# Splitting the decay multiply between two engines, and reordering the down projection, in a two-layer hybrid encoder

## The chip, the cores and the metric

The kernel runs on one core of a Trainium2 chip. Its engines are TensorE (matmuls, PE in the rows), VectorE (DVE), ScalarE (ACT), GpSimd (POOL) and SyncE (SP), which here only issues DMAs. Each runs its own list of instructions in order, and they wait for one another through semaphores. The metric is the device time of one execution in microseconds. The kernel before takes 1369.73 us (median of three, 1369.59 to 1369.93).

## The reference, cut to what matters

Two layers over 512 prompt rows and 32 sample rows of width 1024, in float32. Each layer projects the normalised rows, runs retention, gated linear attention (GLA) and band attention side by side, projects back, and then applies an MLP of width 4096:

```python
def gla_chunk(S, q, k, v, log_f):
    b = jnp.cumsum(log_f, axis=1)
    diff = b[:, :, None] - b[:, None, :]
    w = jnp.where(mask, jnp.exp(jnp.where(mask, diff, 0.0)), 0.0)
    scores = jnp.sum(q[:, :, None] * k[:, None, :] * w, axis=-1)
    ...
def channel_mix(h, n2, w_up_l, w_down_l):
    u = rmsnorm(h, n2) @ w_up_l
    return (jnp.square(jax.nn.relu(u)) @ w_down_l).astype(h.dtype)
```

## The kernel before

**Units.** Rows lie in the free dimension (T = 544), features in the 128 partitions. A weight unit is 128 x 1024 numbers and yields 128 output features. Full float32 precision is kept by splitting each operand into a high part (ScalarE's copy, `whi`, `xhi`, `zhi`) and the rest (VectorE's subtraction, `wlo`, `xlo`, `zlo`); a plain unit is 8 input tiles (kc) x 2 halves of the rows x 3 products = 48 matmuls of 272 columns (`products`, line 1685 in the rows). `whi` and `wlo` have two buffers each, so unit n+2 is split (`split`, L539, and `rest`, L984) only when unit n is done. Its PSUM bank pair is also that of unit n, so it must have been read out.

**The MLP.** Four groups per layer. A group makes 1024 hidden features from eight up units by a faster matrix scheme (`product`, in pairs), squares them into `zhi` and `zlo` (two last tiles by `last_rest_z`, L1526), and then runs eight down units, D0 to D7 here (`down + m` in the code). D0 and D1 are interleaved so that TensorE has work while the last tiles (kc 6 and 7) are made. After each down unit VectorE multiplies PSUM by r2, the squared norm factor, into `sq` (`scaled`, L1550, which frees the bank), and GpSimd adds `sq` to `h` (L504). r2 is made once per layer by a scaling and two reciprocals (L1591, L1596), from a sum that GpSimd reduces over the partitions. In layer 0's last group, ScalarE also makes the next layer's `xhi` and squares after each add (`next_x`, between two splits, L542 and L548), and VectorE `xlo` (L989) and the sum of squares (L1006).

**The levels.** GLA's scores within a chunk of 64 are made by halving: at six levels H = 32, 16, ..., 1, VectorE subtracts a reference from the cumulated gate (`level_x`, L1106), ScalarE takes exponentials of both sides (`level_f`, L707), VectorE multiplies the lower side by k and the upper by q (`level_qk`, L1120, one instruction of 128 x 1088, two of 128 x 512 at H = 32), TensorE multiplies the two (`QK`), and VectorE copies the result into `Pm` and `Ps` by a mask (L1206, L1211). F and QK have two buffers each. The first scores, of the diagonal, are read out at L1166 and L1170. The order of all engines is written out by slots (half units) in tables; a level's work on TensorE lies between pieces of projection units.

What TensorE waits for ahead of a plain unit:

```python
pe.wait_ge(sems["w_lo"], unit + 1)
...
pe.wait_ge(sems["unit_read"], unit - 1)
```

## Time and profile before

| | us |
|---|---|
| median of three runs | 1369.73 |
| the profiled execution | 1369.59 |
| its span, first to last instruction | 1367.8 |
| TensorE matmuls busy | 1338.8 (98%) |
| VectorE busy | 970.7 (71%) |
| ScalarE busy | 644.5 (47%) |
| GpSimd busy | 118.6 (9%) |

Busy time is the union of an engine's instructions. Matmuls overlap in the pipe, so a row of 0.29 us starts some 0.13 us after the one before it, and a TensorE that is never idle in the rows is one that always had a matmul under way. An idle time in brackets names what ended it. The granted clock is 1.00 where TensorE runs at 2.4 GHz and 0.50 at 1.2 GHz.

### The profile page before, as it was taken

The page shows a single profiled execution, that of the slowest core. Times are in us where ns is not written, and L with a number is a line of the kernel's source. Part 1 is how long each engine was busy: PE and PEld are TensorE (multiplying, and loading weights), DVE is VectorE, ACT ScalarE, POOL GpSimd, SP SyncE. Part 2 cuts the span into 40 slices and gives each one's busy share as a digit, 9 for nine tenths or more (in the row PEclk, how much of TensorE's full clock was granted, in tenths as well). Part 3 has the DMA queues.
Part 4 walks back from the last instruction along what each step waited for, and adds up shares of the span by engine and source line. Part 5 has one row for each costly group of instructions (what it writes and reads, how often), then busy time and mean ns, then how long its engine had stood idle before and what let it go on. Part 6 is the DMA issues. An engine that isn't in the chain of part 4 may idle for free. (4 is left out here: it accounts for less than half of the span.)

```text
span 1367.8 us, 28726 instructions
## 1 busy us (share of the span) xinstructions
PE 1338.8 (98%) x12206; PEld 1296.8 (95%) x12206; DVE 970.7 (71%) x1480; ACT 644.5 (47%) x1051; POOL 118.6 (9%) x93
## 2 busy tenths in 40 slices
PE   9999999999999999999999999999999999999996
PEld 8999889899999999999998999888999999999995
DVE  6897766778767567666759967767885776756753
ACT  5423555746526337255433345566572462542741
POOL 0000000012020110200200000000211102011011
PEclk9999999999999999999999999999999999999997
DMA  6223333222222223223221223431222232222311
GB/s 232 70 67 102 100 101 120 79 85 86 99 102 78 97 90 108 80 91 109 84 74 49 69 86 124 130 104 63 93 87 100 78 109 93 88 98 93 96 60 66
DMA packets 50639, 127.83 MB, mean 93 GB/s; under 512 B 8400, under 2 KB 17744, under 8 KB 50512
## 3 DMA queue, kind: packets, MB, share of 16 engines
q1 hardware_dynamic: 50224, 125.44, 27.5%
q8 instruction: 97, 1.59, 0.4%
q10 hardware_dynamic: 288, 0.55, 0.1%
q14 instruction: 30, 0.25, 0.1%
HBM read 118.77 MB, written 7.21 MB: 92 GB/s over the span
## 5 line engine op out<-in xcount | busy, mean ns | idle before, releaser
L1685 PE MATMUL PS<-zhi,wlo 128*128 128x272 f32 x1280 | 370.4, 289 | 0.0
L1685 PE MATMUL PS<-zhi,whi 128*128 128x272 f32 x1280 | 368.8, 288 | 0.4 <-DVE wlo L984 0.4
L1685 PE MATMUL PS<-zlo,whi 128*128 128x272 f32 x1280 | 368.3, 288 | 0.0
L539 ACT ACTIVATE whi<-raw 128x1024 fp32r<-128x1024 f32 x136 | 143.7, 1058 | 308.8 <-PE PS L1685 303.9
L1685 PE MATMUL PS<-xhi,whi 128*128 128x272 f32 x896 | 268.9, 300 | 2.3 <-DVE wlo L984 2.2
L1685 PE MATMUL PS<-xhi,wlo 128*128 128x272 f32 x896 | 258.9, 289 | 0.0
L1685 PE MATMUL PS<-xlo,whi 128*128 128x272 f32 x896 | 258.5, 289 | 0.0
L1685 PEld LDWEIGHTS PS<-zhi,whi 128*128 128x128 f32 x1280 | 241.0, 188 | 0.9 <-DVE wlo L984 0.9
L1685 PEld LDWEIGHTS PS<-zlo,whi 128*128 128x128 f32 x1280 | 241.2, 188 | 0.0
L1685 PEld LDWEIGHTS PS<-zhi,wlo 128*128 128x128 f32 x1280 | 240.6, 188 | 0.0
L984 DVE TENSOR_TENSOR wlo<-raw,whi 128x1024 fp32r<-128x1024 f32 x136 | 209.3, 1539 | 39.9 <-ACT whi L539 39.0
L1685 PEld LDWEIGHTS PS<-xhi,whi 128*128 128x128 f32 x896 | 169.3, 189 | 13.5 <-issue 8.9
L1685 PEld LDWEIGHTS PS<-xlo,whi 128*128 128x128 f32 x896 | 169.6, 189 | 0.2
L1685 PEld LDWEIGHTS PS<-xhi,wlo 128*128 128x128 f32 x896 | 169.2, 189 | 0.0
L504 POOL TENSOR_TENSOR h<-h,sq 128x544 f32<-128x544 f32 x62 | 84.6, 1364 | 603.7 <-DVE sq L1550 603.7
L1550 DVE TENSOR_TENSOR sq<-PS,r 128x544 f32<-128x544 f32 x62 | 44.9, 725 | 117.9 <-PE PS L1685 117.0
L1685 PE MATMUL PS<-Xh,whi 128*128 128x272 f32 x384 | 111.5, 290 | 0.0
L1685 PE MATMUL PS<-Xh,wlo 128*128 128x272 f32 x384 | 111.2, 290 | 0.0
L1685 PE MATMUL PS<-Xl,whi 128*128 128x272 f32 x384 | 110.4, 288 | 0.0
L1685 PE MATMUL PS<-Th,R1l 128*128 128x272 f32 x256 | 74.1, 290 | 0.0
L1685 PE MATMUL PS<-Th,R1h 128*128 128x272 f32 x256 | 74.0, 289 | 0.0
L1685 PE MATMUL PS<-Tl,R1h 128*128 128x272 f32 x256 | 73.7, 288 | 0.0
(287 smaller groups left out, 2427.8 us busy)
## 6 DMA issues: line engine op xcount, KB each, us to landing
raw<-in_wu SPq DMA_DIRECT2D x199, 512.0 KB, 3.5
Bh<-in_bias SPq DMA_DIRECT2D x16, 256.0 KB, 4.0
h<-in_x SPq DMA_DIRECT2D x8, 272.0 KB, 6.2
out_k_t<-att_k SPq DMA_DIRECT2D x8, 272.0 KB, 4.4
out_y_t<-y SPq DMA_DIRECT2D x8, 272.0 KB, 2.7
kct<-in_ck SPq DMA_DIRECT2D x8, 256.0 KB, 3.3
cvb<-in_cv SPq DMA_DIRECT2D x8, 256.0 KB, 4.0
out_v_p<-vtk SPq DMA_DIRECT2D x8, 256.0 KB, 2.2
```

The costliest lines, as they stand in the source:

```text
L504: nc.gpsimd.tensor_tensor(h[:, m, :], h[:, m, :], sq[m % 2][:, :], ALU.add) \
L539: nc.scalar.activation(whi[n % SPL][:, :], raw[n % RAW][:, :], ACT.Copy).then_inc(sems["w_hi"], 1)
L984: nc.vector.tensor_tensor(wlo[n % SPL][:, :], raw[n % RAW][:, :], f32(whi[n % SPL][:, :]), ALU.subtract).then_inc(sems["w_lo"], 1)
L1550: nc.vector.tensor_tensor(halves(sq[m % 2]), PS[:, 2 * (n % 2):2 * (n % 2) + 2, 0:HT], halves(r2), ALU.mult).then_inc(sems["unit_read"], 1)
L1685: return nc.tensor.matmul(out, lhsT, rhs, start=start, stop=stop, skip_group_check=True)
```

## The change

Four edits. (1) The multiply by k of each level goes from VectorE to GpSimd (`level`, before its sums of squares); VectorE keeps the multiply by q (`level_q`), and TensorE waits for both counts. (2) r2 is made after `last_rest_z` instead of ahead of `add_c22` of the group's last pair. (3) In the down loop the split's rest of the next unit comes ahead of `scaled`. (4) On TensorE, D1's pieces kc 0 to 5 come ahead of D0's last piece (kc 6, 7), and D1's own last piece behind it; before, only kc 0 and 1 did.

```diff
@@ -252,9 +253,7 @@
         arena = place[0]
 
         Z = 4 * PW
-        gkq = at("gkq", [P, 2 * PW], zone)
-        gk, gq = gkq[:, 0:PW], gkq[:, PW:2 * PW]
-        gv, gb = (at(n, [P, PW], zone + i * Z) for i, n in ((2, "gv"), (3, "gb")))
+        gk, gq, gv, gb = (at(n, [P, PW], zone + i * Z) for i, n in enumerate(["gk", "gq", "gv", "gb"]))
         F = [at(f"F{i}", [P, PW], zone + (4 + i) * Z) for i in range(2)]
         qe_g = at("qe_g", [P, PW], zone + 6 * Z)
         QK = [at("QK0", [P, PW], zone + 7 * Z), at("QK1", [P, PW], arena)]
...
@@ -484,6 +483,22 @@
                             pool.wait_ge(sems[f"stored{s}"], nth(f"stored{s}", 0))
                     nc.gpsimd.memset(O[:, 16 * HD:], 0.0).then_inc(sems["o_cleared"], 1)
                     nc.gpsimd.memset(S[:, :, 0, :], 0.0).then_inc(sems["s_cleared"], 1)
+
+                    def level(l):
+
+                        H = LEVELS[l]
+                        pool.wait_ge(sems["lev_f"], nth("lev_f", 2 * (l + 1)))
+                        if l >= 2:
+                            pool.wait_ge(sems["pe_lev"], nth("pe_lev", l - 1))
+                        for g, c0, c1 in level_parts(H):
+                            f, q, k = (blocks(t, c0, c1, H) for t in (F[l % 2], QK[l % 2], gk))
+                            ins = nc.gpsimd.tensor_tensor(q[:, :, 0, :], f[:, :, 0, :], k[:, :, 0, :], ALU.mult)
+                        ins.then_inc(sems["qk_pool"], 1)
+
+                    pool.wait_ge(sems["unit_read"], nth("unit_read", 2))
+                    for l in range(len(LEVELS)):
+                        level(l)
+
 
                     for m in range(KC):
                         pool.wait_ge(sems["squared"], nth("squared", KC + m + 1))
...
@@ -1098,7 +1113,7 @@
 
                         H = LEVELS[l]
                         if l >= 2:
-                            dve.wait_ge(sems["qk_ready"], nth("qk_ready", l - 1))
+                            dve.wait_ge(sems["qk_pool"], nth("qk_pool", l - 1))
                         for g, c0, c1 in level_parts(H):
                             f, b = blocks(F[l % 2], c0, c1, H), blocks(gb, c0, c1, H)
                             nb = (c1 - c0) // (2 * H)
...
@@ -1107,18 +1122,16 @@
                                                           b.rearrange("p b x h -> p b (x h)"), ref, ALU.subtract)
                         ins.then_inc(sems["lev_x"], 1)
 
-                    def level_qk(l):
+                    def level_q(l):
 
                         H = LEVELS[l]
                         dve.wait_ge(sems["lev_f"], nth("lev_f", 2 * (l + 1)))
                         if l >= 2:
                             dve.wait_ge(sems["pe_lev"], nth("pe_lev", l - 1))
                         for g, c0, c1 in level_parts(H):
-                            f, qk = (blocks(t, c0, c1, H) for t in (F[l % 2], QK[l % 2]))
-                            kq = gkq[:, c0:c1]
-                            kq = bass.AP(kq.tensor, kq.offset, [kq.ap[0], (2 * H, (c1 - c0) // (2 * H)), (PW + H, 2), (1, H)])
-                            ins = nc.vector.tensor_tensor(qk, f, kq, ALU.mult)
-                        ins.then_inc(sems["qk_ready"], 1)
+                            f, q, k = (blocks(t, c0, c1, H) for t in (F[l % 2], QK[l % 2], gq))
+                            ins = nc.vector.tensor_tensor(q[:, :, 1, :], f[:, :, 1, :], k[:, :, 1, :], ALU.mult)
+                        ins.then_inc(sems["qk_dve"], 1)
 
                     def stage(st):
                         what = st[0]
...
@@ -1160,7 +1173,7 @@
 
                             kind = st[1]
                             if kind == GLA:
-                                level_qk(0)
+                                level_q(0)
                             dve.wait_ge(sems["pe_diag"], nth("pe_diag", kind + 1))
                             for p in range(2):
                                 nc.vector.tensor_tensor(
...
@@ -1185,12 +1198,12 @@
                             l = st[1]
                             H = LEVELS[l]
                             if l + 1 < len(LEVELS):
-                                level_qk(l + 1)
+                                level_q(l + 1)
                             if l + 2 < len(LEVELS):
                                 level_x(l + 2)
                             elif l + 2 == len(LEVELS):
 
-                                dve.wait_ge(sems["qk_ready"], nth("qk_ready", 5))
+                                dve.wait_ge(sems["qk_pool"], nth("qk_pool", 5))
                                 for g in range(2):
                                     b, f = (t[:, g * T:g * T + TP].rearrange("p (n c) -> p n c", c=CH) for t in (gb, F[0]))
                                     nc.vector.tensor_tensor(f, b[:, :, CH - 1:CH].to_broadcast([P, NC, CH]), b, ALU.subtract)
...
@@ -1586,15 +1599,6 @@
                             if more:
                                 sums(j + 1)
                                 sum_s2(j + 1)
-                            if g == 0 and not more:
-                                dve.wait_ge(sems["ss_all"], nth("ss_all", 1))
-                                nc.vector.tensor_scalar(r2[:, :], rstd[:, :], 1.0 / D, EPS, ALU.mult, ALU.add) \
-                                    .then_inc(sems["r2_steps"], 1)
-                                for a in range(2):
-                                    c = slice(a * HT, (a + 1) * HT)
-                                    dve.wait_ge(sems["r2_steps"], nth("r2_steps", a + 1))
-                                    nc.vector.reciprocal(r2[:, c], r2[:, c]).then_inc(sems["r2_steps"], 1)
-                                dve.wait_ge(sems["r2_steps"], nth("r2_steps", 3))
                             add_c22(j)
                             if more:
                                 sum_s4(j + 1)
...
@@ -1606,12 +1610,21 @@
                                 rest(down + 1)
                         add_c21(j0 + QUADS - 1)
                         last_rest_z(j0 + QUADS - 1)
+                        if g == 0:
+                            dve.wait_ge(sems["ss_all"], nth("ss_all", 1))
+                            nc.vector.tensor_scalar(r2[:, :], rstd[:, :], 1.0 / D, EPS, ALU.mult, ALU.add) \
+                                .then_inc(sems["r2_steps"], 1)
+                            for a in range(2):
+                                c = slice(a * HT, (a + 1) * HT)
+                                dve.wait_ge(sems["r2_steps"], nth("r2_steps", a + 1))
+                                nc.vector.reciprocal(r2[:, c], r2[:, c]).then_inc(sems["r2_steps"], 1)
+                            dve.wait_ge(sems["r2_steps"], nth("r2_steps", 3))
                         for m in range(1, KC):
-                            scaled(m - 1, g)
                             if m < KC - 1:
                                 rest(down + m + 1)
                             elif g == GROUPS - 1:
                                 rest(UNITS)
+                            scaled(m - 1, g)
                             if g < GROUPS - 1:
                                 if m == KC - 3:
                                     sums(j0 + QUADS)
...
@@ -1769,7 +1782,8 @@
                             b0 = 2 * (l % 2)
                             if piece == 0:
                                 take(b0, b0 + 1)
-                                pe.wait_ge(sems["qk_ready"], nth("qk_ready", l + 1))
+                                pe.wait_ge(sems["qk_pool"], nth("qk_pool", l + 1))
+                                pe.wait_ge(sems["qk_dve"], nth("qk_dve", l + 1))
                             for p, g, c in chunks(piece):
                                 r, o, e = slice(64 * p, 64 * p + 64), g * T + c * CH, 64 * (c % 2)
                                 rhs = t[r, o:o + CH].rearrange("p (b x h) -> p b x h", x=2, h=H)[:, :, 1, :]
...
@@ -2094,9 +2108,9 @@
                         products(down, (zhi, zlo), (4, 5), first=False, last=False, ready=z_ready)
                         begin(down + 1)
                         pe.wait_ge(sems["c21"], layer * PAIRS + j)
-                        products(down + 1, (zhi, zlo), (0, 1), last=False)
+                        products(down + 1, (zhi, zlo), all_kc[:6], last=False)
                         products(down, (zhi, zlo), (6, 7), first=False, ready=z_ready)
-                        products(down + 1, (zhi, zlo), all_kc[2:], first=False)
+                        products(down + 1, (zhi, zlo), (6, 7), first=False)
                         for m in range(2, KC):
                             begin(down + m)
                             products(down + m, (zhi, zlo), all_kc)
```

TensorE before, at the end of D0 in layer 0's first group: its last three matmuls (`whi_53`, `wlo_55`) and the next three of D1 (`whi_54`, `wlo_56`).

```order
L1685 MATMUL PS<-zhi,whi_53 128x272
L1685 MATMUL PS<-zlo,whi_53 128x272
L1685 MATMUL PS<-zhi,wlo_55 128x272
L1685 MATMUL PS<-zhi,whi_54 128x272
L1685 MATMUL PS<-zlo,whi_54 128x272
L1685 MATMUL PS<-zhi,wlo_56 128x272
```

36 rows of D1 follow before D2 begins; in the changed kernel 12 do. There, the last three of D1 and the first of D2, with what D2 waits for:

```order
L1698 MATMUL PS<-zhi,whi_54 128x272
L1698 MATMUL PS<-zlo,whi_54 128x272
L1698 MATMUL PS<-zhi,wlo_56 128x272
L1698 MATMUL PS<-zhi,whi_53 128x272 [waits unit_read,w_lo]
L1698 MATMUL PS<-zlo,whi_53 128x272
L1698 MATMUL PS<-zhi,wlo_55 128x272
```

The total of matmuls is the same, 24 of them went from behind D0's last piece to ahead of it.

VectorE at the same place, before: the last hidden tiles, then a scaling (`sq`) ahead of each rest (`wlo`).

```order
L1521 SCALAR_TENSOR_TENSOR cb_160<-cb_160 128x544 [waits c21]
L1526 TENSOR_TENSOR zlo<-cb_160,zhi 128x544 [waits z_hi] x2
L1550 TENSOR_TENSOR sq_64<-PS,r_63 128x544 [waits sq_used,unit_done]
L984 TENSOR_TENSOR wlo_55<-raw_51,whi_53 128x1024 [waits w_hi]
L1550 TENSOR_TENSOR sq_65<-PS,r_63 128x544 [waits sq_used,unit_done]
```

And in the changed kernel, with r2 behind `zlo` and each rest ahead of the scaling:

```order
L1534 SCALAR_TENSOR_TENSOR cb_161<-cb_161 128x544 [waits c21]
L1539 TENSOR_TENSOR zlo<-cb_161,zhi 128x544 [waits z_hi] x2
L1615 TENSOR_SCALAR r_63<-rstd 128x544 [waits ss_all]
L1620 RECIPROCAL r_63<-r_63 128x272 [waits r2_steps] x2
L999 TENSOR_TENSOR wlo_55<-raw_51,whi_53 128x1024 [waits w_hi,r2_steps]
L1563 TENSOR_TENSOR sq_64<-PS,r_63 128x544 [waits sq_used,unit_done]
L999 TENSOR_TENSOR wlo_56<-raw_52,whi_54 128x1024 [waits w_hi]
```

The wlo that D2 needs comes one place earlier and the scaling that frees its bank one later.

GpSimd in the changed kernel, in layer 0: the seven multiplies by k (`gk`) now between the clearing of S and the sums of squares.

```order
L485 MEMSET S 128x2x64
L495 TENSOR_TENSOR QK_107<-F_104,gk 128x8x32 [waits lev_f,unit_read]
L495 TENSOR_TENSOR QK_107<-F_104,gk 128x8x32
L495 TENSOR_TENSOR QK_108<-F_105,gk 128x34x16 [waits lev_f]
L495 TENSOR_TENSOR QK_107<-F_104,gk 128x68x8 [waits pe_lev,lev_f]
L495 TENSOR_TENSOR QK_108<-F_105,gk 128x136x4 [waits pe_lev,lev_f]
L495 TENSOR_TENSOR QK_107<-F_104,gk 128x272x2 [waits pe_lev,lev_f]
L495 TENSOR_TENSOR QK_108<-F_105,gk 128x544 [waits pe_lev,lev_f]
L510 TENSOR_SCALAR ssum<-sq_64 128x544 [waits squared]
```

None of the seven stood there before; each takes half the elements of the VectorE instruction of its level.

## Rows read from the trace of the kernel before

**Rows 1.** The page's busy time of each engine: us (share of the span) xinstructions.
```profile
PE 1338.8 (98%) x12206; PEld 1296.8 (95%) x12206; DVE 970.7 (71%) x1480; ACT 644.5 (47%) x1051; POOL 118.6 (9%) x93
```

**Rows 2.** TensorE's waits: engine line <- releaser: us in total, times, longest us.
```profile
PE PS L1685 <- DVE Ps L1170: 2.9, 2, 1.4
...
PE PS L1799 <- DVE rk L1182: 1.1, 2, 0.6
```

**Rows 3.** Busy time by stretch: length, PE PEld DVE ACT POOL (xcount), clock, DMA, GB/s.
```profile
500.00:600.00 100.00, 100.00 (x795) 100.00 (x794) 66.57 (x76) 43.53 (x59) 11.12 (x9) 1.00 0.26 88
```

**Rows 4.** Timeline at D0's end, first group: start, duration us, engine, line, out<-in [idle].
```profile
366.41 0.29 PE L1685 MATMUL PS<-zhi,whi 128*128 128x272 f32 x1
...
366.61 0.72 DVE L1550 TENSOR_TENSOR sq<-PS,r 128x544 f32<-128x544 f32 x1 [1.88 <-PE PS L1685]
...
366.67 1.06 ACT L539 ACTIVATE whi<-raw 128x1024 fp32r<-128x1024 f32 x1 [2.70 <-PE PS L1685]
...
367.43 1.35 POOL L504 TENSOR_TENSOR h<-h,sq 128x544 f32<-128x544 f32 x1 [35.80 <-DVE sq L1550]
...
367.76 2.10 DVE L984 TENSOR_TENSOR wlo<-raw,whi 128x1024 fp32r<-128x1024 f32 x1 [0.42 <-ACT whi L539]
...
367.92 0.28 PE L1685 MATMUL PS<-zhi,whi 128*128 128x272 f32 x1
...
371.13 0.72 DVE L1550 TENSOR_TENSOR sq<-PS,r 128x544 f32<-128x544 f32 x1 [1.27 <-PE PS L1685]
```

**Rows 5.** Timeline at the first level of layer 0: a release of TensorE by VectorE.
```profile
51.78 0.20 DVE L1170 TENSOR_TENSOR Ps<-PS,dm_sb 32x64 f32<-32x64 f32 x1
...
52.09 0.33 PE L1685 MATMUL PS<-QK 64*64 64x32 f32 x9 [1.43 <-DVE Ps L1170]
```

**Rows 6.** Timeline of VectorE: the two reciprocals of r2 in layer 0.
```profile
355.53 3.74 DVE L1596 RECIPROCAL r<-r 128x272 f32<-128x272 f32 x2
```

**Rows 7.** Timeline of VectorE and GpSimd where they run side by side.
```profile
320.33 1.23 DVE L1444 TENSOR_TENSOR wlo<-Sx,whi 128x1024 fp32r<-128x1024 f32 x1
...
320.93 1.84 POOL L492 TENSOR_TENSOR ssum<-ssum,sq 128x544 f32<-128x544 f32 x1 [3.62 <-ACT sq L743]
...
321.83 2.02 DVE L1444 TENSOR_TENSOR wlo<-raw,whi 128x1024 fp32r<-128x1024 f32 x1
```

**Rows 8.** Timeline at the end of layer 0, from D6's end on.
```profile
673.54 0.72 DVE L1550 TENSOR_TENSOR sq<-PS,r 128x544 f32<-128x544 f32 x1 [1.46 <-PE PS L1685]
...
675.73 0.75 ACT L542 ACTIVATE xhi<-h,sm 128x544 fp32r<-128x544 f32 x1 [1.07 <-POOL h L504]
...
676.39 0.64 ACT L548 ACTIVATE nt<-h 128x544 f32<-128x544 f32 x1
...
678.03 0.77 DVE L989 SCALAR_TENSOR_TENSOR xlo<-h,sm,xhi 128x544 fp32r<-128x544 f32 x1
```

**Rows 9.** Timeline of TensorE: its two longest waits after the first matmul.
```profile
9.24 0.57 PE L1685 MATMUL PS<-xhi,whi 128*128 128x272 f32 x1 [2.19 <-DVE wlo L984]
...
1350.04 1.23 PE L2107 MATMUL PS<-ones,ssum 128*128 128x1 f32 x7 [1.95 <-DVE ssum L1648]
```

**Rows 10.** Busy time and granted clock behind three waits, columns as in rows 3.
```profile
9.50:12.50 3.00, 3.00 (x14) 3.00 (x14) 3.00 (x5) 3.00 (x6) 0.00 (x0) 0.50 1.06 413
...
53.00:56.00 3.00, 3.00 (x52) 2.81 (x51) 3.00 (x5) 0.32 (x1) 0.00 (x0) 1.00 0.55 171
...
1350.00:1351.00 1.00, 0.96 (x7) 0.96 (x7) 0.00 (x0) 0.00 (x0) 0.00 (x0) 0.77 0.00 0
```

**Rows 11.** Timeline of the last level's operands and of the transposes behind the levels.
```profile
74.16 1.56 DVE L1120 TENSOR_TENSOR QK<-F,gkq 128x1088 f32<-128x1088 f32 x1
...
76.42 0.67 PE L1685 MATMUL PS<-QK 64*64 64x32 f32 x32
...
81.14 0.26 DVE L1211 COPY_PREDICATED Ps<-lm_sb,PS 32x32 f32<-32x32 uint32 x1
...
81.54 0.63 PE L1799 MATMUL PS<-ident,gv 128*128 128x128 f32 x4
```

More of the change, by code:

```diff
@@ L102 @@
     w_in0=400, w_in1=400, w_in2=400, w_in3=400, w_hi=68, w_lo=68, unit_done=68, unit_read=68, pe_low=1,
-    low_read=1, pe_rms=1, pe_z=2, z_act=4, z_min=2, cum_ready=2, r2_steps=3, lev_x=6, lev_f=12, qk_ready=6, pe_lev=6, lev_read=6, pe_diag=2, diag_read=2, qe_act=1, qe_dve=1, kd_arg=1, kd_act=1, kd_ready=1,
+    low_read=1, pe_rms=1, pe_z=2, z_act=4, z_min=2, cum_ready=2, r2_steps=3, lev_x=6, lev_f=12, qk_pool=6,
+    qk_dve=6, pe_lev=6, lev_read=6, pe_diag=2, diag_read=2, qe_act=1, qe_dve=1, kd_arg=1, kd_act=1, kd_ready=1,
     dec_ready=1, pe_tok=4, tok_read=4, pe_kv=2, state_ready=32, state_s_ready=4, pe_out=2, out_act=2, out_dve=4,
@@ L341, in hybrid_encoder @@
             "pe_low", "low_read", "pe_rms", "pe_z", "z_act", "z_min", "cum_ready",
-            "r2_steps", "lev_x", "lev_f", "qk_ready", "pe_lev", "lev_read",
+            "r2_steps", "lev_x", "lev_f", "qk_pool", "qk_dve", "pe_lev", "lev_read",
             "pe_diag", "diag_read", "qe_act", "qe_dve", "kd_arg", "kd_act", "kd_ready", "dec_ready",
```

## The prediction, made before the run

> **What bounds the kernel now.** First the engines' busy time on the page: the matmuls are busy for 98% of the span [rows 1], so a change helps only where TensorE waits, and hurts where it makes TensorE wait. Then TensorE's waits, longest total first: those this change could touch are 2.9 us before the first level of the gated heads, in two equal parts (one per layer), and 1.1 us, again two, before the transposes of rk [rows 2]. Then the busy time by stretch: from 500 to 600 us, all of it MLP, TensorE is busy for 100.00 us [rows 3]. So the reordered matmuls of the MLP stand where nothing waits. Last, the timelines of the three places where instructions move. One execution is read throughout, 1369.59 us (span 1367.8 and 1.8 around it), 0.14 under the median of 1369.73.
>
> **The down units, eight times.** Each MLP group ends in eight down units of 48 matmuls. I number them D0 to D7. D0 and D1 are interleaved. Before, D0's last piece (kc 6 and 7) came ahead of six pieces of D1; now it comes ahead of two. From D0's end to D1's the vector engine's rows show 366.61 to 371.13, 4.52 us for 36 matmuls [rows 4], 0.1256 us each. A piece pair of 12 is 1.51 us and a unit 6.03 us.
> D2 needs two things from D0's end on: its weights split (ScalarE's copy to whi, VectorE's rest to wlo), since whi and wlo have two buffers, and D0's bank read out by the scaling to sq, since its bank is D0's too. Before, 4.52 us of matmuls covered both: wlo was ready at 369.86. After, 1.51 us cover them, and the scaling stands behind the rest on VectorE. From [rows 4]: ScalarE starts its copy at 366.67, takes 1.06, ends at 367.73; the rest starts at 367.76. The 2.10 in that row has a GpSimd add beside it, which now comes later; where none runs, a subtraction of this size takes 1.23 [rows 7], so it ends at 368.99. The scaling starts some 0.08 before that end (consecutive instructions overlap so: 676.39 stands ahead of 675.73 + 0.75 in [rows 8]), takes 0.72, and ends at 369.63. TensorE starts 0.11 after such a release (51.98 to 52.09 [rows 5]), at 369.74. Its 12 matmuls starting at 366.41 are through at 367.92 [rows 4]. The stall is 1.82 us. Eight groups give **+14.6**. Bounds: 1.1 if the bank were already free (wlo alone, 369.0), 2.0 if the stopped engine restarts slowly; so 9 to 16.
> What the move buys is an earlier-covered wait for zlo of kc 6 and 7. There was no such wait: TensorE is busy throughout 500 to 600 us, which holds the end of a group [rows 3]. So 0.
> **The scaling behind the rest, elsewhere.** In D3 to D7 the pair takes 3.0 us of a 6.03 us unit: hidden, with GpSimd's add pushed 2.3 us later. That matters where somebody waits for the add (next part).
> **The reciprocals moved.** The two of them take 3.74 us, with the step ahead some 4.2 [rows 6]. They now run behind the last zlo. VectorE stood idle for 1.88 there [rows 4], the zlo come 4.2 earlier in that group, and D0 ends 3.0 later: of 9.1 us they fill 4.2. So 0. That cover gone, they would cost up to 4.2 once a layer.
>
> **The end of layer 0.** In the last group ScalarE does, between two splits, the next layer's x: it waits for GpSimd's add of tile m-1 (which follows the scaling), writes xhi and squares, and only then splits the next unit. VectorE, behind the scaling, does xlo of the tile before, which reads two SBUF tensors. What that does to GpSimd is in [rows 7]: an add issued at 320.93 beside such an instruction ends at 322.77, 1.21 after the vector instruction's end at 321.56, and took 1.84 instead of 1.35; the next two-input vector instruction then took 2.02 instead of 1.23. They wait for each other. One turn of the new chain is then 1.09 (split) + 1.15 (rest) + 0.72 (scaling) + 0.70 (xlo holds) + 1.21 (add) + 0.03 + 0.66 + 0.64 (xhi, squares) less 0.1 overlap = 6.1 us against the unit's 6.03 [rows 4, 7, 8]. It does not recover. And it starts late: D1 ends 1.51 after D0, while ScalarE is held by tile 0 until 5.7 after D0. So the split of every later unit begins 2.5 to 3 us after it could. TensorE is just served (slack 0.4 falling to 0), but the last turn shows: scaling of D6 at 3.0 after that late split, add 1.9 later, xhi 0.75, xlo 0.77, so xlo of tile 6 is ready some 9.6 us after D6's end (2.8 + 3.0 + 1.9 + 0.8 + 0.8, and 0.3 of starts), and TensorE wants it at 6.03. Before it was ready at 678.80, 5.3 after 673.54 [rows 8]. Stall **+3.6**; if GpSimd and VectorE don't hold each other, 0.2. Behind a gap of 2.19 us [rows 9] the clock stood at 0.50 (1.2 GHz) [rows 10]: at that level 14 matmuls went in 3 us, where 795 in 100 us [rows 3] make 23.9, so 10 of 0.1256 are lost. A gap of 3.6 should do the same: **+1.4**. In layer 1 there is no xlo and no xhi, the turn is under 5.5 us, and the end is as before.
>
> **The levels.** VectorE no longer multiplies k, half of six instructions of about 1.3 us a layer (the last 1.56 [rows 11]): some 3.6 us less. GpSimd gets 544 elements six times, 1.35 each by its add of the same size [rows 4]. Both halves are released by the same ScalarE instruction and both read two SBUF tensors, so they go one behind the other: 1.35 + 0.65 = 2.0 where 1.3 stood. Other two-input vector instructions (the wlo rests, the differences F<-gb, cos and sin by rstd) are hit as they fall, by 0.87 in the row (2.10 less 1.23). Per layer the bounds are -2.0 (the whole first wait of 1.45 and the rk wait of 0.55 given back [rows 2]) and +1.6 (six times 0.87 less 3.6). Following level by level: +0.4 at level 0, where the two halves collide ahead of the wait that TensorE already has; level 5 had 0.7 of room (75.72 against 76.42) and the bank for the gv transposes 0.14 (81.40 against 81.54) [rows 11]; VectorE reaches level 5 about 1.3 late, and is full from there to the rk transposes, so it doesn't catch up. I take +1.3 a layer, nearer the upper end because the room is so small: **+2.6**.
> The Trainium skill (SBUF — State Buffer, "SBUF: two separate sides") says that the pair of ports shared by VectorE and GpSimd is an exclusive lock: whichever starts first holds it for the whole instruction. By that rule alone every one of the 1.35 us would be lost where both are ready, 8.1 less 3.6, so 4.5 a layer and 9.0 in all, in place of 2.6; the row's 0.87 comes from a partial overlap and agrees with it, and I stay with the smaller value since VectorE's PSUM-reading instructions run beside.
>
> **Sum:** 14.6 + 3.6 + 1.4 + 2.6 = 22.2, and 1369.6 + 22.2 = **1391.8 us**.
>
> **Rivals.**
> (a) *The clock falls in the eight stalls too.* Gaps of 1.95 and 2.19 us [rows 9] had a fall behind them (0.77 in the first us, 0.50), one of 1.43 us [rows 5] had none (1.00 at 53 to 56) [rows 10]; mine are 1.8, nearer the first two. Against it, both falls stood next to light work (warm-up products of ones; sums of one column), mine stand between full units. If each falls: 8 x 1.3 = 10, 1402; if some do, between.
> [...]
> (b) *The layer-end chain doesn't build up*, GpSimd getting its turn at once: a turn is 5.6 and shrinks; 0.2 in place of 5.0: 1387.
> (c) *D2 waits only for its weights*, the bank being free in time: stalls 1.1, so 1386. Against it, D2's first matmul waits for both counts.
> (d) *Faster:* the levels give back all they can, and the stalls don't exist since split, rest and scaling fit into the 12 matmuls. 1369.6 - 2 x 2.0 = 1365.6. It decides at 1.51 us; the chain is 3.3 by the rows, so it would need instructions of half their length. That leaves it almost nothing. A neutral outcome needs the same.
> Chances: forecast 0.62, (a) 0.15, (b) 0.12, (c) 0.08, (d) 0.02, no change 0.01. The forecast's own range is 1388 to 1395. For 8 in 10 I take 1385 to 1399: (b) and (c) inside, (a) in part. Faster by over 0.2% (2.7 us, about what this kernel's measurement can tell) 0.02, within 0.01, slower 0.97.
>
> **What would show it.** TensorE's waits would have a new entry, for sq's scaling (not for wlo), 8 times about 1.8. D0's end to D1's end would be 1.5 us in VectorE's rows, and the wlo rest there 1.2 in place of 2.1. At layer 0's end one wait for xlo of 3 to 4 us, with the clock at 0.50 behind it. GpSimd would have 14 more instructions, of about 1.35 (0.65 in level 0's pairs), with a few vector rows near 2 us beside. The forecast is wrong if the stalls' sum is under 9 or over 17, if the clock falls within MLP groups, or if the levels end earlier than before relative to their layer.

## The result and the profile after

The changed kernel takes 1393.64 us (median of four, 1393.18 to 1395.85) against 1369.66 before (median of four): slower by 24.0 us, ratio 1.0179, interval 1.0162 to 1.0197. Forecast was 1391.8, with 1388 to 1395 as its own range.

The profiled execution after is one of the longer ones, 1395.68 us with a span of 1393.9. First the page's busy times, which answer to [rows 1]:

```profile
PE 1344.4 (96%) x12206; PEld 1300.3 (93%) x12206; DVE 947.0 (68%) x1480; ACT 643.3 (46%) x1051; POOL 155.4 (11%) x107
```

VectorE is 24 us less busy and GpSimd 37 more. Of the 26.1 us that the span is longer, TensorE is idle for 20.5 (49.5 for 29.0); for the other 5.6 it is busy with the same number of matmuls, most of it in the stretches at half clock that are shown below. The waits of the changed kernel, which answer to [rows 2] (engine, line and what it waited for, then us in total, times, the longest):

```profile
PE PS L1698 <- DVE sq L1563: 13.6, 8, 1.8
PE PS L1698 <- DVE Ps L1183: 3.7, 2, 1.8
PE PS L1698 <- DVE wlo L999: 3.6, 4, 2.9
PE PS L1698 <- DVE xlo L1004: 2.9, 1, 2.9
PE PS L1698 <- DVE QK L1133: 1.0, 3, 0.3
PE PS L1813 <- DVE Ps L1224: 1.3, 2, 0.6
PE PS L1813 <- DVE rk L1195: 1.1, 2, 0.6
```

New are the first row, eight waits for the scaling, and the fourth, one for xlo; the fifth and sixth are new too and belong to the levels. The second was 2.9 before, and the last is as it was. The third holds the wait for the very first weights (2.9; it was 2.19 before [rows 9] and lies between 1.7 and 3.3 in the other runs), which no edit touches.

**D0 to D2, group 0.** The timeline of the changed kernel, which answers to [rows 4] (start, duration, engine, line, what it does, in brackets its idle time before and what ended it):

```profile
373.24 1.06 ACT L554 ACTIVATE whi<-raw 128x1024 fp32r<-128x1024 f32 x1 [5.70 <-PE PS L1698]
374.41 1.23 DVE L999 TENSOR_TENSOR wlo<-raw,whi 128x1024 fp32r<-128x1024 f32 x1 [1.98 <-ACT whi L554]
374.76 1.06 ACT L554 ACTIVATE whi<-raw 128x1024 fp32r<-128x1024 f32 x1 [0.45 <-PE PS L1698]
375.55 0.72 DVE L1563 TENSOR_TENSOR sq<-PS,r 128x544 f32<-128x544 f32 x1
376.42 0.36 PE L1698 MATMUL PS<-zhi,whi 128*128 128x272 f32 x1 [1.76 <-DVE sq L1563]
376.62 0.28 PE L1698 MATMUL PS<-zlo,whi 128*128 128x272 f32 x1
```

D0 ends just ahead of 373.24, D1 just ahead of 374.76: 1.52 us apart, where [rows 4] has 4.52. Split, rest and scaling go one behind the other and TensorE starts 3.18 us after the split does (forecast 3.07). A wait in the rows begins with the end of the last matmul's row, so it is shorter than what the stop costs. The full price is read from one group to the next, first D2's start in groups 1 and 2 of the changed kernel, then D0's end in group 1 before (in group 0 it is at 366.61 [rows 4]):

```profile
469.08 0.36 PE L1698 MATMUL PS<-zhi,whi 128*128 128x272 f32 x1 [1.68 <-DVE sq L1563]
561.74 0.36 PE L1698 MATMUL PS<-zhi,whi 128*128 128x272 f32 x1 [1.69 <-DVE sq L1563]
```

```profile
457.35 0.72 DVE L1550 TENSOR_TENSOR sq<-PS,r 128x544 f32<-128x544 f32 x1 [1.88 <-PE PS L1685]
```

The changed kernel needs 92.66 us for a group and the kernel before 90.74. That is **1.92 us a group, 15.4 in all**.

**End of layer 0.** The changed kernel's rows of three engines, which answer to [rows 8]:

```profile
680.03 0.75 ACT L557 ACTIVATE xhi<-h,sm 128x544 fp32r<-128x544 f32 x1 [3.83 <-POOL h L519]
681.24 1.04 ACT L554 ACTIVATE whi<-raw 128x1024 fp32r<-128x1024 f32 x1
682.31 1.23 DVE L999 TENSOR_TENSOR wlo<-raw,whi 128x1024 fp32r<-128x1024 f32 x1 [1.73 <-ACT whi L554]
683.45 0.72 DVE L1563 TENSOR_TENSOR sq<-PS,r 128x544 f32<-128x544 f32 x1
684.09 0.78 DVE L1004 SCALAR_TENSOR_TENSOR xlo<-h,sm,xhi 128x544 fp32r<-128x544 f32 x1
684.25 1.82 POOL L519 TENSOR_TENSOR h<-h,sq 128x544 f32<-128x544 f32 x1 [4.25 <-DVE sq L1563]
686.11 0.75 ACT L557 ACTIVATE xhi<-h,sm 128x544 fp32r<-128x544 f32 x1 [3.83 <-POOL h L519]
692.94 0.79 DVE L1004 SCALAR_TENSOR_TENSOR xlo<-h,sm,xhi 128x544 fp32r<-128x544 f32 x1 [0.23 <-ACT xhi L557]
693.78 0.55 PE L1698 MATMUL PS<-xhi,whi 128*128 128x272 f32 x1 [2.92 <-DVE xlo L1004]
```

From 680.03 to 686.11 is one turn of the chain: 6.08 us (forecast 6.1), against a unit's 6.03. The add beside xlo takes 1.82 where 1.35 stood. Behind the wait the clock fell, at 694.70 to 697.70 and again after the first level's wait in layer 1 (columns: stretch, length, TensorE busy and count, granted clock, DMA share, GB/s):

```profile
694.70:697.70 3.00, 3.00 (x17) 0.57 0.03 5
738.00:741.00 3.00, 3.00 (x40) 0.54 0.55 165
469.00:472.00 3.00, 2.92 (x23) 1.00 0.77 212
```

The last row is behind the wait at D2 of group 1: no fall. There was none behind any of the eight in this execution.

**Where its 26.1 us are** (1395.68 less 1369.59): the eight stalls 15.4; from the first wait in layer 0's MLP to layer 1's first level 12.84 more than before, less four stalls and 0.4 for that level's longer wait, so 4.7 for the end of layer 0; levels 1.6 in layer 0 and 1.7 in layer 1, and 1.3 for the clock at 738; a fall of the clock at 150 behind a wait of 1.1 us that the kernel before has as well, 1.1; 0.8 at the start and 0.6 less at the end. Three of the other four executions are some 2 us shorter with a mean clock of 0.993 or 0.994 instead of 0.991, so they had one or two falls fewer.

### The profile page after: what moved, and what is told of

Its sections match the earlier page's. It is cut to its first block and busy times, and to the rows that moved or that the text cites. A ratio compares the mean times of both kernels' runs of the same rounds, so it can differ in the third digit from the quotient of the medians.

```text
span 1393.9 us, 28762 instructions
## 1 busy us (share of the span) xinstructions
PE 1344.4 (96%) x12206; PEld 1300.3 (93%) x12206; DVE 947.0 (68%) x1480; ACT 643.3 (46%) x1051; POOL 155.4 (11%) x107
## 5 line engine op out<-in xcount | busy, mean ns | idle before, releaser
L999 DVE TENSOR_TENSOR wlo<-raw,whi 128x1024 fp32r<-128x1024 f32 x136 | 169.1, 1243 | 178.3 <-ACT whi L554 177.4
L519 POOL TENSOR_TENSOR h<-h,sq 128x544 f32<-128x544 f32 x62 | 102.1, 1650 | 606.5 <-DVE sq L1563 606.5
L1698 PEld LDWEIGHTS PS<-Xh,whi 128*128 128x128 f32 x384 | 72.4, 189 | 0.6 <-DVE wlo L1457 0.4
```

The source lines that it names most:

```text
L519: nc.gpsimd.tensor_tensor(h[:, m, :], h[:, m, :], sq[m % 2][:, :], ALU.add) \
L999: nc.vector.tensor_tensor(wlo[n % SPL][:, :], raw[n % RAW][:, :], f32(whi[n % SPL][:, :]), ALU.subtract).then_inc(sems["w_lo"], 1)
L1698: return nc.tensor.matmul(out, lhsT, rhs, start=start, stop=stop, skip_group_check=True)
```

## Experiments

All times are medians, with the ratio's interval where small differences count. The runs of the kernel before beside them had a median of 1369.81 for the first four experiments below, 1369.94 for r2 alone, rest first alone, four tiles and the diagonal first, and 1369.88 for seven tiles, three levels, xlo ahead and rk ahead.

### Scaled first again

The changed kernel, with only this put back:

```diff
+                            scaled(m - 1, g)
                             if m < KC - 1:
                                 rest(down + m + 1)
                             elif g == GROUPS - 1:
                                 rest(UNITS)
-                            scaled(m - 1, g)
```

> The changed kernel with only edit (3) undone: the scaling stands ahead of the rest again. My theory: D2 waits for split, rest and bank, and the reorder of TensorE is what took the cover. The scaling now runs beside the split, but GpSimd's add then lies beside the rest, which takes 2.10 in place of 1.23 [rows 4, 7]: D0's end to D2's start is 3.3 us where the changed kernel has 3.2, so the eight stalls grow by 0.1 each, +1.0. At layer 0's end the turn of 6.08 falls to that of the kernel before and the wait for xlo goes, with the slow clock behind it: -4.7. In all 1390 us. Rival, that the scaling behind the rest is what the stalls consist of: they shrink to about 1.1 each and the end goes too, 1383. Rival, that the end of layer 0 is late because of the eight stalls and not because of the scaling's place: the wait for xlo stays near 3 and the time is 1394 to 1395.

Measured: **1396.76 us** (1394.53 to 1398.37), 3.1 more than with the edit and not 3.6 less. The waits by themselves came out as my theory has them. D2 starts at 470.27 and 563.08, 92.81 apart, so the stall costs 2.07 a group, 0.15 more than 1.92; what ends it is wlo, and there is no wait for xlo. What I had wrong is the clock:

```profile
375.95 0.39 PE L1698 MATMUL PS<-zhi,whi 128*128 128x272 f32 x1 [1.88 <-DVE wlo L999]
470.27 0.39 PE L1698 MATMUL PS<-zhi,whi 128*128 128x272 f32 x1 [1.81 <-DVE wlo L999]
563.08 0.39 PE L1698 MATMUL PS<-zhi,whi 128*128 128x272 f32 x1 [1.81 <-DVE wlo L999]
655.89 0.39 PE L1698 MATMUL PS<-zhi,whi 128*128 128x272 f32 x1 [1.80 <-DVE wlo L999]
```

From 375.95 to 470.27 is 94.32, 1.51 more than the next group, in which the clock stood at 1.00. So **a fall in the MLP costs 1.5 us**. It fell behind four of the eight waits (groups 0 and 3 of both layers) and behind both first levels. The four in the MLP are 6.0, and of the two at the levels I had counted one, 1.3 more. Together they are 7.3 in the profiled execution, which is about the 6.8 between expected and measured, and they turn a gain into a loss.

### TensorE's order back

The changed kernel, with D0's last piece ahead again:

```diff
-                        products(down + 1, (zhi, zlo), all_kc[:6], last=False)
+                        products(down + 1, (zhi, zlo), (0, 1), last=False)
                         products(down, (zhi, zlo), (6, 7), first=False, ready=z_ready)
-                        products(down + 1, (zhi, zlo), (6, 7), first=False)
+                        products(down + 1, (zhi, zlo), all_kc[2:], first=False)
```

> The changed kernel with only edit (4) undone: D0's last piece comes ahead of six pieces of D1 again. My theory: no stall at D2 (4.52 us cover 3.2); at layer 0's end the turn of 6.08 against 6.03 stays, the split of D1's successor starts 1.1 late instead of 2.2, and the wait for xlo of tile 6 is 1.7 us with 0.2 for the restart, perhaps with a slow clock behind it; the levels cost what they cost, 2.9 to 4. In all 1374.5 us, 1373.5 to 1377. Rival, that rest ahead of scaled makes the stalls by itself: 8 x 1.9 stay, 1389. Rival, that the chain at the end builds up only because of the stall at D2: no wait for xlo, 1372.6.

Measured: **1379.11 us** (1378.52 to 1379.44). All eight stalls are gone, and the wait for xlo is there and has the size expected (1.86). The total is 2 over my range, again for the clock, which fell behind both first levels' waits (1.83) and behind that for xlo: waits of 3.4 and 2.0 and three falls of 1.3 to 1.5 make 9.6, measured 9.3.

### The levels alone

> The kernel before with only edit (1), the multiply by k on GpSimd. My theory, from the profile of the changed kernel: 1.65 and 1.73 us in the two layers (the wait ahead of level 0 grows by 0.4, new waits of 0.3, 0.35 and 0.63 at levels 4, 5 and the gv transposes), and 1.3 more where the clock falls behind the 1.8 us wait: 1373.1 without, 1374.4 to 1375.7 with it. Rival, that the split of the multiply pays by itself and the loss came from the other edits: 1367 to 1369. Rival, that the levels are free and the rest of the changed kernel's loss lies elsewhere: 1369.7.

Measured: **1374.72 us** (1374.07 to 1375.79), ratio 1.0038 (1.0025 to 1.0051): +4.9, with TensorE's new waits as in the changed kernel (1.83 ahead of level 0; 0.26, 0.34 and 0.63 later) and one fall of the clock in the profiled execution. The split does not pay.

### TensorE's order alone

> The kernel before with only edit (4), TensorE's order of D0 and D1. My theory: eight stalls of (3.30 + 0.1 - 1.51), 1.9 to 2.1 us, put down to wlo and not to sq's scaling: +16, 1386 us, and nothing at the end of layer 0. If the clock falls behind each of them, 1.3 more each: 1396. Rival, that edit (3) is needed for the stall, the bank being what D2 waits for: under 1.1 each, 1378 or less.

Measured: **1390.5 us** (1388.19 to 1391.98). There are eight waits of 1.81 put down to wlo, none at the layer's end, and three falls behind them (groups 0 and 3 in layer 0, group 3 in layer 1): 8 x 2.05 and 3 x 1.5 are 20.9, measured 20.7. I had 1386 without falls and 1396 with one behind each. D2 of group 1, in rows of VectorE and GpSimd, is as I had expected it, with the bank free early and the rest held:

```profile
465.34 2.08 DVE L984 TENSOR_TENSOR wlo<-raw,whi 128x1024 fp32r<-128x1024 f32 x1 [0.43 <-ACT whi L539]
465.00 1.34 POOL L504 TENSOR_TENSOR h<-h,sq 128x544 f32<-128x544 f32 x1 [51.65 <-DVE sq L1550]
467.34 0.71 DVE L1550 TENSOR_TENSOR sq<-PS,r 128x544 f32<-128x544 f32 x1
```

The rest waits for the add to end (466.34) and takes 2.08. So the order of TensorE makes the stall whether the scaling stands ahead or behind, and a free bank is worth nothing when the add takes the gain.

### r2 alone

> The kernel before with only edit (2), r2 made behind the last zlo of group 0. My theory: 4.2 us of VectorE in 9.1 us of room, nothing waits: 1369.8, within 0.5. Rival: the reciprocals end after D0 does, so the first scaling and the bank are late and D2 or GpSimd's add waits: up to 1371 to 1374. Rival: the earlier zlo help: 1368 or less.

Measured: **1370.04 us**, ratio 1.0000 (0.9991 to 1.0009). It costs nothing and gives nothing.

### Rest first alone

> The kernel before with only edit (3), the split's rest ahead of the scaling. My theory: no stall at any D2; at layer 0's end the same wait of about 1.85 us for xlo as with all edits but (4), 0.16 more for the restart, and a slow clock behind it in some or all executions, 1.3: 1372 without, 1373.3 with it. Rival, that the layer's end needs edits (1), (2) or (4) beside it to be late: 1369.8.

Measured: **1373.62 us** (1372.92 to 1374.23), ratio 1.0027 (1.0017 to 1.0038). There are no waits at D2, one of 1.86 for xlo and one fall behind it, as expected.

### Four tiles and seven tiles ahead

The changed kernel, with `all_kc[:4]` and then `all_kc[:7]` in place of `all_kc[:6]`, the rest of D1 behind D0's last piece.

> The changed kernel, but with D0's last piece behind four tiles of D1 (kc 0 to 3) and not six, so 24 matmuls, 3.01 us, cover a chain of 3.2. My theory: the stall is the chain less the cover: 0.2 each by the sum, 0.1 to 0.2 more for the restart, 2.5 in all in place of 15.4; the end of layer 0 stays as in the changed kernel (wait of 2.9 for xlo, since D2 starts at the same time after D0) and so do the levels, 4.9: 1381.5, 1380 to 1383. Rival, that a stall comes whenever D0's end is moved behind D1, of a fixed size: 1390 or more.

> The changed kernel with D0's last piece behind seven tiles of D1 and not six: 6 matmuls, 0.75 us, cover a chain of 3.2. It asks two things of the stalls: whether their size is the chain less the cover, and whether longer ones bring the slow clock. My theory: waits of 2.45 in place of 1.70, so +6.0 over the changed kernel, and the clock falls behind all eight, 1.4 each, since it fell behind 7 of 16 waits of 1.8 to 1.9 and behind all of 2.9: 1393.6 + 6.0 + 11 = 1411, 1407 to 1412. Rival, that the clock doesn't answer to the length of the wait (a fall being as likely behind 1.7 as behind 2.5): 1399.5 to 1402.

Measured: **1382.88 us** (1382.24 to 1383.97) with four and **1405.86** (1405.67 to 1405.93) with seven. D2 of one group and the next, first of the kernel with four tiles, then of that with seven (groups 0 and 1 of layer 1):

```profile
465.72 0.37 PE L1698 MATMUL PS<-zhi,whi 128*128 128x272 f32 x1 [0.17 <-DVE sq L1563]
556.86 0.37 PE L1698 MATMUL PS<-zhi,whi 128*128 128x272 f32 x1 [0.17 <-DVE sq L1563]
```

```profile
1065.10 0.36 PE L1698 MATMUL PS<-zhi,whi 128*128 128x272 f32 x1 [2.51 <-DVE sq L1563]
1158.50 0.36 PE L1698 MATMUL PS<-zhi,whi 128*128 128x272 f32 x1 [2.44 <-DVE sq L1563]
```

The groups are 91.14 and 93.40 us, 0.40 and 2.66 over the 90.74 of before. Cover and loss together are 3.01 + 0.40, 1.51 + 1.92 and 0.75 + 2.66: 3.41, 3.43 and 3.41. **The stall is 3.4 us less the cover**, the restart included. With four tiles the sum by these terms is 8 x 0.40, 4.7 for the end of the layer and 4.9 for the levels, 1382.7, inside my range; I had given the stalls 2.5 in all, and they are 3.2. With seven the clock fell behind five of the eight waits and not behind all: 8 x 2.66 is 21.3, 5 x 1.5 is 7.5, the levels 4.9, and the wait for xlo is only 1.50, 1.8 with its restart. That makes 35.5, measured 36.0. The wait for xlo is 1.42 shorter than the changed kernel's 2.92, about what the fall in the same group costs: while TensorE is slow the chain catches up. That is a reading of one execution, not tested. Of the clock, my theory with seven tiles missed by 5 us and its rival by 4; neither holds.

### Three levels on GpSimd

> The kernel before with edit (1) for three of the six levels only: GpSimd multiplies by k at levels 1 to 3, where in the changed kernel its instructions took 1.34 to 1.38 and VectorE's were not held; levels 0, 4 and 5 stay one instruction of VectorE's, as before. GpSimd starts behind VectorE's multiply of level 0. My theory: the 4.9 us that edit (1) costs come from the three levels at which two instructions with two SBUF operands each lie side by side (0, 4, 5), so nothing is lost here: no wait of 1.83 ahead of level 0, none at levels 4 and 5: 1369.8, within 0.7. Rival, that the handoff to GpSimd costs as such (a second semaphore, a slower engine): 1372 to 1374. Rival, that VectorE's shorter instructions now pay: 1368.5 or less.

The edit's core, in the kernel before with edit (1):

```diff
-                    for l in range(len(LEVELS)):
+                    pool.wait_ge(sems["qk_dve"], nth("qk_dve", 1))
+                    for l in range(1, 4):
                         level(l)
```

Measured: **1369.88 us**, ratio 0.9998 (0.9989 to 1.0007), and no new wait. The handoff itself is free at these levels. What costs is the collision of two instructions with two SBUF operands each. At level 4 of the changed kernel GpSimd's half lies beside VectorE's product of cos and rstd, which takes 2.03 where it took 0.73, and makes VectorE's own half late:

```profile
67.73 1.60 POOL L495 TENSOR_TENSOR QK<-F,gk 128x544 f32<-128x544 f32 x1 [4.33 <-ACT F L722]
67.89 2.03 DVE L1060 TENSOR_TENSOR nt<-cos_sb,rstd 128x544 f32<-128x544 f32 x1 [0.71 <-PE PS L1698]
```

Level 5, GpSimd's half, VectorE's and TensorE behind them:

```profile
75.45 2.14 POOL L495 TENSOR_TENSOR QK<-F,gk 128x544 f32<-128x544 f32 x1 [6.12 <-ACT F L722]
76.05 2.13 DVE L1133 TENSOR_TENSOR QK<-F,gq 128x544 f32<-128x544 f32 x1
78.33 0.84 PE L1698 MATMUL PS<-QK 64*64 64x32 f32 x36 [0.34 <-DVE QK L1133]
```

Alone the halves take 1.34 to 1.38 and 0.72, and at level 0 VectorE's two pieces take 1.68 together, 0.4 more than the 1.28 of the undivided ones before. At level 5 GpSimd's half is issued at 75.45 beside a rest (74.91 to 76.14) and VectorE's at 76.05 beside GpSimd's: each is held until the other engine's has ended, and they end at 77.59 and 78.18. With three levels moved, level 5 is again the one instruction of VectorE's:

```profile
73.49 1.56 DVE L1143 TENSOR_TENSOR QK<-F,gkq 128x1088 f32<-128x1088 f32 x1
60.14 1.38 POOL L497 TENSOR_TENSOR QK<-F,gkq 128x544 f32<-128x544 f32 x1 [3.10 <-ACT F L725]
60.32 2.28 DVE L1002 TENSOR_TENSOR wlo<-raw,whi 128x1024 fp32r<-128x1024 f32 x1
```

The last two rows show a collision that stays (a rest held to 2.28) and costs nothing, since nobody waits for it. The freed VectorE time gave nothing either.

### xlo ahead of the rest

> The kernel before with edit (3), and in layer 0's and 1's last group xlo and the sum of squares stand ahead of the split's rest and not behind the scaling. So no instruction with two SBUF operands lies beside GpSimd's add. My theory: the turn was 6.08 only because xlo and the add held each other (1.83 for the add); without that the add takes 1.36, a turn is 5.5 against the unit's 6.03, the chain catches up, and the wait for xlo and the clock behind it go: 1370, 1369.5 to 1370.7. Rival, that the add is 1.83 for another reason or the rest's place alone makes the turn: the wait of 1.86 stays, 1373.6 as with edit (3) alone.

Measured: **1370.38 us** (1369.37 to 1370.65), ratio 1.0004 (0.9995 to 1.0013), against 1373.62 with the rest first alone. The add and the next xhi:

```profile
654.04 1.35 POOL L504 TENSOR_TENSOR h<-h,sq 128x544 f32<-128x544 f32 x1 [4.25 <-DVE sq L1550]
655.42 0.75 ACT L542 ACTIVATE xhi<-h,sm 128x544 fp32r<-128x544 f32 x1 [3.35 <-POOL h L504]
661.03 0.75 ACT L542 ACTIVATE xhi<-h,sm 128x544 fp32r<-128x544 f32 x1 [3.36 <-POOL h L504]
```

With nothing of two SBUF operands beside it the add takes 1.35, the turn is 5.61, the chain catches up within three turns, and the wait is gone. The turn is 0.47 shorter than the changed kernel's 6.08, just what the add is shorter (1.35 for 1.82). The collision was the cause.

### The diagonal first, and rk ahead

Two orders that the readings suggested, in the kernel before. The first takes [rows 5]'s wait:

```diff
                             level_x(0)
-                            level_x(1)
...
-                            if kind == GLA:
-                                level_qk(0)
                             dve.wait_ge(sems["pe_diag"], nth("pe_diag", kind + 1))
...
                             dve.wait_ge(sems["diag_read"], nth("diag_read", kind + 1))
+                            if kind == GLA:
+                                level_qk(0)
+                                level_x(1)
```

with gv's read-out behind it, and `level_f(1)` behind the split on ScalarE.

> The kernel before with another order on VectorE and ScalarE ahead of the first level, none of the four edits: the diagonal's scores are read out first (48.62 there now is a read-out of gv), then the multiply of level 0, then the differences of level 1, then gv's read-out; ScalarE takes level 1's exponentials behind the split. It asks whether the 1.43 us wait in each layer [rows 2], the only one of its kind, can be had back. My theory: the scores and level 0's operands are ready at 50.5, before TensorE is there at 50.66, so both waits and their restarts go: 2 x 1.6 = 3.2, 1366.6. Rival, that VectorE is the bound up to the rk transposes, so the time comes back as waits at later levels or at rk: 1369 to 1370.

> The kernel with the diagonal first, and further in each layer the rest of unit 12 (108.89 there in the kernel before) stands behind the scaling of rk and not ahead of the diagonal's read-out of the retention heads. It asks whether the wait for rk [rows 2] can be had back as well. My theory: VectorE reaches the read-out at 108.9 but the scores are there only from 109.4, so of the 1.23 some 0.6 are gained, just the wait of 0.56 and its restart: 2 x 0.7 = 1.4 less than with the diagonal first alone, 1365.7. Rival, that unit 12's weights are then late: a wait of 0.5 to 1 for wlo in its place, 1367 to 1368.

Measured: **1367.1 us** for the first (1365.79 to 1369.18), ratio 0.9981 (0.9972 to 0.9990), and **1365.94** for both (1365.31 to 1368.04), ratio 0.9974 (0.9964 to 0.9985): 3.9 us faster than before and 28 faster than the changed kernel. Rows of the first at level 0, where the operands are ready at 50.41 (49.12 and 1.29) and TensorE takes them at 50.66 without a wait:

```profile
47.55 0.69 DVE L1165 TENSOR_TENSOR Pm<-PS,dm_sb 128x512 f32<-128x512 f32 x1
49.12 1.29 DVE L1122 TENSOR_TENSOR QK<-F,gkq 128x512 f32<-128x512 f32 x2
50.33 1.28 DVE L1108 TENSOR_TENSOR F<-gb 128x1088 f32<-128x1088 f32 x1
50.66 0.67 PE L1687 MATMUL PS<-QK 64*64 64x32 f32 x32
```

Neither rival holds: the time doesn't come back at later levels, and unit 12's weights are not late. The wait for rk (0.56 and 0.37 in the first) is gone in the second's profile, but the 1.2 us between the two medians is within what they scatter, so the second move's own gain is seen in the rows and not shown by the times.

## Why the forecast held, and where it was off

- **D2's stall, 8 x 1.82.** Right: the wait is for sq's scaling, 8 times, and D0's end to D1's is 1.5. Measured 1.92 a group, 15.4 for 14.6. Of the 0.1 the chain has 0.03 in group 1 (split at 465.98, D2 at 469.08: 3.10 for 3.07) and the restart 0.07 (D2's second matmul starts 0.20 after its first and not 0.13). The experiments with four and seven tiles show the form of the term, chain less cover. It is the reorder that makes it, and not the scaling's place: with TensorE's order back the stall is gone, and with the scaling first again it stays.
- **Gains of the reorder and of r2, 0.** Right: no row shows one, and r2 alone is at 1.0000.
- **The scaling elsewhere.** Right by the experiment with edit (3) alone, which has no wait but that at layer 0's end.
- **End of layer 0, 3.6 + 1.4.** The turn was 6.08 for 6.1. The stall is 3.2 for 3.6 (the row's 2.92 and the restart), the fall of the clock 1.5 for 1.4 (ten matmuls of 0.1256, from which the sum took its 1.4, make 1.26), and the whole 4.7 for 5.0. The chain started 2.6 late at D2's end (split at 663.00), as put, and xlo was ready 9.2 after D6's end where I had 9.6: the last turn is the step that was too long. The mechanism is shown by moving xlo away from the add.
- **Levels, 2.6.** The term that was mis-sized: alone they cost 4.9, and the interval of their ratio, 1.0025 to 1.0051, excludes 2.6. The waits were 3.4 of it (+0.4 at level 0 was right; 0.3, 0.3 and 0.6 at levels 4 or 5 and the gv transposes in place of 0.9 a layer), and the rest is a clock fall that I had weighed only for the MLP. I took the row behind 1.43 us as a sign that this wait is harmless [rows 10] and didn't ask what 1.83 would do. The prediction also had both halves go one behind the other at every level. They do at levels 0 and 5 only, since at 1 to 4 GpSimd's half is through, or within 0.3 us of its end, when VectorE gets to its own; at level 3 it holds a rest that nobody waits for, and at level 4 the product of cos and rstd. The Trainium skill's rule of the exclusive pair of ports (SBUF — State Buffer, "SBUF: two separate sides") would have made 9.0 as the prediction applied it, to all six levels. The rows agree with the rule itself, each instruction held until the other's end (2.13 and 2.14 at level 5), but only two of the levels put the halves side by side.
- **Rival (a), the clock in the MLP.** It did not come in the changed kernel's profile and came in its neighbours: behind 7 of 16 waits of 1.80 to 1.88 at D2, 5 of 8 of 2.44 to 2.51, none of 8 of 1.68 to 1.76. My reason against it, that the falls stood next to light work, is refuted: full units lay on both sides of these. So the forecast didn't hold for the reason given. Whether it was luck, or came of waits that are 0.1 us shorter than the neighbours', is open: in all profiles the clock fell behind 4 of 49 waits up to 1.76 us and behind 24 of 40 from 1.80 on, but no run changes that 0.1 alone. With the rest of the kernel the same, the clock fell behind none of the eight waits with four tiles (0.2 us) and with six (1.7), and behind five of eight with seven (2.4 to 2.5).
- **Rival (b)** would be true if xlo did not lie beside the add; **(c)** did not come, since the wait is for sq, and its price of 1.1 was wrong too: with the bank free early, as in the experiments with the scaling ahead, the wait is as long, since the add holds the rest. **(d)** had nothing for it.
- **The sum.** By parts measured alone or from group to group: 15.4 + 4.7 + 4.9 + 0 = 25.0, measured 24.0. Forecast 22.2. The parts were off by +0.8, -0.3 and +2.3, so the levels make most of it; what is between 25.0 and 24.0 is within what one fall of the clock moves.

## What to carry to other kernels

When two units are interleaved to cover a late operand, the second unit's matmuls are also the cover for the first one's handoff (split, rest, bank): count what is left behind the first unit's last matmul against the chain that starts there; the loss was the chain less the cover at all three covers tried. Before moving half of a VectorE instruction to GpSimd, look at what reads two SBUF operands beside it; where they would lie side by side, both get longer. And a wait just ahead of a stage that VectorE feeds can be attacked by the order of that engine's own reads: here two moves gave 3.9 us without any new instruction.

## What the runs showed of the hardware

The granted clock fell from 1.00 to 0.50 (2.4 to 1.2 GHz) in the middle of full work, for about 3 us, at 1.1 to 1.5 us each. Of the waits over 1 us in the 14 profiled executions, those at the kernel's start and end left out, it fell behind 4 of the 28 of 1.11 us that every kernel has twice; behind none of 12 of 1.43, the one of 1.50 and the changed kernel's 8 of 1.68 to 1.76; behind 8 of 12 of 1.82 to 1.84 ahead of level 0, 7 of 16 of 1.80 to 1.88 at D2, both of 1.86 and both of 2.9 for xlo, and 5 of 8 of 2.44 to 2.51. Below 1.8 us it is rare and above it more frequent than not, but within 1.80 to 2.51 a longer wait is not clearly answered more surely, and what decides is open. The Trainium skill (TensorE: Matmul & The Clock Gate, "Why this matters for your kernels") asks for no long idle gaps between bursts; these rows show falls behind gaps as short as 1.1 us. A change that adds a wait of 1.8 should be given half a fall beside it, 0.7 us: the pooled share above is 15 of 28.

A TensorE that stops pays 0.22 to 0.26 us beyond the wait that its rows show (0.40 for 0.17, 1.92 for 1.69, 2.07 for 1.81, 2.66 for 2.44). The rows show both parts: the last matmul's row ends 0.29 after its start, where the next would have started after 0.13, and the second matmul behind the wait starts 0.20 to 0.23 after the first and not 0.13.
